# Both mixers: the first gate projection stands inside the banded attention's loop, one token tile after the other in one PSUM bank, and its weights are loaded ahead of the modulation's

### What is the reference?

```python
def mixing_sublayer(h, w_in, b_forget, ret_norm, w_o_ret, w_o_fox, w_out):
    proj = h @ w_in
    rq, rk, rv, rg, fq, fk, fv, ff, gate_r, gate_f = split_cols(proj)
    ret = retention_chunkwise(rope(to_heads(rq, RET_HEADS)), rope(to_heads(rk, RET_HEADS)), to_heads(rv, RET_HEADS))
    ...
    y_ret = (jax.nn.silu(rg) * ret) @ w_o_ret
    log_f = jax.nn.log_sigmoid((ff + b_forget).astype(jnp.float32))
    fox = forgetting_attention(to_heads(fq, FOX_HEADS), to_heads(fk, FOX_HEADS), to_heads(fv, FOX_HEADS),
                               log_f.transpose(0, 2, 1))
    y_fox = from_heads(fox) @ w_o_fox
    merged = jax.nn.sigmoid(gate_r) * y_ret + jax.nn.sigmoid(gate_f) * y_fox
    return merged @ w_out
...
    mod_l = (silu_c @ w_ada[i] + b_ada[i])[:, None, :]
```

### What does the change do?

On PE, gr0's matmuls are made by a generator, `early_gate`, token tile by token tile in bank 4: tile 0 in iterations 0 to 3 (two row blocks, that is six matmuls, in each), tile 1 in iterations 9 and 10 (four row blocks, twelve matmuls, in each). Bank 4 leaves the attention's rotation, which has four banks now. ACT splits gr0's p0 with rg's parts and p1 to p3 in the retention loop; DVE makes the four low halves in steps 0 to 3 of that loop. ACT copies each tile's result out (iterations 4 and 10) and takes the sigmoid later, in place. SP loads gr0's two chunks right behind rg's, before ada0.

```diff
+        EARLY = (2, 2, 2, 2, 0, 0, 0, 0, 0, 4, 4)
...
 pe_mix
+            def early_gate(mine):
+                for t in range(2):
+                    bank[f"{s} gr0 {t}"] = 4
+                    pe_free(q, 4)
+                    for m in mine:
...
+                        q.wait_ge(*lo_done.at(m))
+                        for j in range(kk):
...
+                            e.matmul(o, h, hi[:, j, :], start=r == 0, stop=False)
+                            e.matmul(o, h, lo[:, j, :], start=False, stop=False)
+                            x = e.matmul(o, ll, hi[:, j, :], start=False, stop=r == 7)
...
+                            if t and j == kk - 1:
+                                pe.also(f"used {m}")
+                            yield
+                    freed[4] = [(act, f"{s} gr0 kept {t}")]
...
-            rot = Banks([4, 0, 1, 2, 3])
+            rot = Banks([0, 1, 2, 3])
+            early = early_gate([m for k0 in (0, 4) for m in plan(f"{s} gr0", w, k0, 4, OFF["gr"], 512, gain)])
...
+                for _ in range(EARLY[i]):
+                    next(early)
...
-                    pe_proj(e, q, f"{s} {go}{h}", w, OFF[go] + 512 * h, 512, XTh, XTl, [0, 1], bb, gain)
...
+                    if h or go == "gf":
...
+                        pe_proj(e, q, f"{s} {go}{h}", w, OFF[go] + 512 * h, 512, XTh, XTl, [0, 1], bb, gain)
 act_mix
-            parts_of("rg")
+            hi_parts(e, q, of[f"{s} rg"][0])
+            hi_parts(e, q, of[f"{s} rg"][0])
...
             for h in range(5):
+                hi_parts(e, q, of[f"{s} gr0"][0], 1)
                 next(fill, None)
...
+                if i in (4, 10):
+                    t = 0 if i == 4 else 1
+                    q.wait_ge(*pe.at(f"{s} gr0 {t}"))
+                    q.wait_ge(*pe.at(f"{s} ret 3"))
+                    e.activation(half_of(m_q, t), PS[4][:, :], ACT.Copy, scale=rs[t]).then_inc(
+                        *act.up(f"{s} gr0 kept {t}"))
...
+                        if h == 0 and go == "gr":
+                            q.wait_ge(*act.at(f"{s} gr0 kept {t}"))
+                            e.activation(half_of(m_q, t), half_of(m_q, t), ACT.Sigmoid).then_inc(
+                                *act.up(f"{s} gr0 sig {t}"))
+                            continue
 dve_mix
-            parts_of("rg")
+            lo_parts(e, q, of[f"{s} rg"][0])
+            lo_parts(e, q, of[f"{s} rg"][0])
...
                 if h in (1, 2):
                     decay_spread(h - 1)
+                lo_parts(e, q, of[f"{s} gr0"][0], 1)
                 next(fill, None)
...
-                            e.tensor_tensor(m, m_p[t], y, ALU.mult).then_inc(*dve.up(f"{s} gr{h} gated {t}"))
+                            e.tensor_tensor(m, m_p[t] if h else half_of(m_q, t), y, ALU.mult).then_inc(
+                                *dve.up(f"{s} gr{h} gated {t}"))
 sp_mix
-            for name in ("rq", "rk", "rv", "fv", "ff", "fq", "fk", "rg"):
+            for name in ("rq", "rk", "rv", "fv", "ff", "fq", "fk", "rg", "gr0"):
```

More of the change, by code:

```diff
@@ L862, in pe_mix @@
             pe_norm(e, q, s, rot)
+            def early_gate(mine):
[3 more added lines that the diff above has]
+                    for m in mine:
+                        n, k, kk = parts[m]
+                        hi, lo = halves_at(m)
+                        q.wait_ge(*lo_done.at(m))
+                        for j in range(kk):
+                            r = chunks[n][1] + k + j
+                            h, ll, o = tile(XTh, t)[:, r, :], tile(XTl, t)[:, r, :], PS[4][:, :]
+                            e.matmul(o, h, hi[:, j, :], start=r == 0, stop=False)
+                            e.matmul(o, h, lo[:, j, :], start=False, stop=False)
+                            x = e.matmul(o, ll, hi[:, j, :], start=False, stop=r == 7)
+                            if r == 7:
+                                x.then_inc(*pe.up(f"{s} gr0 {t}"))
+                            elif t and j == kk - 1:
+                                x.then_inc(*pe.up())
+                            if t and j == kk - 1:
+                                pe.also(f"used {m}")
+                            yield
+                    freed[4] = [(act, f"{s} gr0 kept {t}")]
             def project(name, ncol=512):
@@ L1015, in pe_mix @@
                 pass
+            for _ in early:
+                pass
             for h in range(2):
                 for wo, go, (xh, xl), name in (("w_o_ret", "gr", RT, "rT"), ("w_o_fox", "gf", FT, "fT")):
-                    bb = [pe_bank(q, f"{s} {go}{h} {t}", rot) for t in range(2)]
-                    pe_proj(e, q, f"{s} {go}{h}", w, OFF[go] + 512 * h, 512, XTh, XTl, [0, 1], bb, gain)
-                    for t in range(2):
-                        freed[bb[t]] = [(act, f"{s} {go}{h} sig {t}")]
+                    if h or go == "gf":
+                        bb = [pe_bank(q, f"{s} {go}{h} {t}", rot) for t in range(2)]
+                        pe_proj(e, q, f"{s} {go}{h}", w, OFF[go] + 512 * h, 512, XTh, XTl, [0, 1], bb, gain)
+                        for t in range(2):
+                            freed[bb[t]] = [(act, f"{s} {go}{h} sig {t}")]
                     if h == 0 and go == "gf":
@@ L1140, in act_mix @@
                 for wo, go in (("w_o_ret", "gr"), ("w_o_fox", "gf")):
-                    parts_of(f"{go}{h}")
+                    if h or go == "gf":
+                        parts_of(f"{go}{h}")
                     if h == 0 and go == "gf":
@@ L1144, in act_mix @@
                     for t in range(2):
+                        if h == 0 and go == "gr":
[3 more added lines that the diff above has]
+                            continue
                         q.wait_ge(*pe.at(f"{s} {go}{h} {t}"))
-                        if go == "gr":
-                            q.wait_ge(*(dve.at(f"{s} gr0 gated {t}") if h else pe.at(f"{s} pT 7")))
+                        if go == "gf":
+                            q.wait_ge(*(dve.at(f"{s} merged 0{t}") if h else dve.at(f"{s} fT {t} lo")))
                         else:
-                            q.wait_ge(*(dve.at(f"{s} merged 0{t}") if h else dve.at(f"{s} fT {t} lo")))
+                            q.wait_ge(*pe.at(f"{s} pT 7"))
                         e.activation((m_p if go == "gr" else m_ab)[t], PS[bank[f"{s} {go}{h} {t}"]][:, :], ACT.Sigmoid,
@@ L1372, in sp_mix @@
                 for name in ("gr", "w_o_ret", "gf", "w_o_fox"):
-                    for m in of[f"{s} {name}{h}"]:
-                        load_chunks(e, q, m)
+                    if h or name != "gr":
+                        for m in of[f"{s} {name}{h}"]:
+                            load_chunks(e, q, m)
             for h in range(2):
```

### What did one profiled run look like?

The page is one execution under the profiler, slowest core; times in us unless marked ns, Lnnn a source line. Parts: engine busy times, 40 slices in busy tenths (PEclk is TensorE's granted clock), DMA queues, the critical chain, the costliest instruction groups (busy, mean ns, idle before and its releaser), DMA issues. The chain is left out here.

```text
span 2445.4 us, 29408 instructions
## 1 busy us (share of the span) xinstructions
PE 2297.8 (94%) x11510; PEld 1823.2 (75%) x11510; DVE 1639.2 (67%) x2432; ACT 1324.2 (54%) x2024; POOL 246.2 (10%) x214
## 2 busy tenths in 40 slices
PE   8999999999999999999989988999988997999996
PEld 7887767888788776788876666777766855778882
DVE  5556455655555645565564777898987467889995
ACT  6555544655555544465534623777763352677870
POOL 0001000000000100000003710111114000110110
PEclk9999999999999999999999998999999998999998
DMA  7765585576676558558641038999993334799995
GB/s 274 258 223 175 206 303 167 186 257 218 213 258 224 190 205 290 167 192 309 237 141 37 1 138 287 375 361 368 351 333 121 122 138 155 275 351 354 352 372 201
DMA packets 177123, 573.78 MB, mean 235 GB/s; under 512 B 20037, under 2 KB 28677, under 8 KB 145232
## 3 DMA queue, kind: packets, MB, share of 16 engines
q1 hardware_dynamic: 152544, 501.93, 57.9%
q10 hardware_dynamic: 13776, 51.58, 5.4%
q0 software_dynamic: 10656, 18.29, 2.1%
HBM read 538.69 MB, written 53.58 MB: 242 GB/s over the span
## 5 line engine op out<-in xcount | busy, mean ns | idle before, releaser
L326 DVE TENSOR_TENSOR LO<-RAW,HI 128x1024 fp32r<-128x1024 f32 x558 | 659.2, 1220 | 214.1 <-ACT HI L312 212.9
L312 ACT ACTIVATE HI<-RAW 128x1024 fp32r<-128x1024 f32 x558 | 569.2, 1055 | 376.9 <-PE PS L386 189.9
L384 PE MATMUL PS<-HI,FR 128*128 128x512 f32 (+1 forms) x1776 | 687.7, 387 | 16.3 <-DVE FR L459 6.9
L386 PE MATMUL PS<-HI,FR 128*128 128x512 f32 (+1 forms) x1776 | 679.6, 383 | 0.0
L385 PE MATMUL PS<-LO,FR 128*128 128x512 f32 (+1 forms) x1776 | 678.9, 382 | 0.0
L312 ACT ACTIVATE HI<-RAW,SM 128x512 fp32r<-128x512 f32 (+2 forms) x576 | 360.7, 681 | 278.2 <-PE PS L386 148.4
L328 DVE SCALAR_TENSOR_TENSOR LO<-RAW,SM,HI 128x512 fp32r<-128x512 f32 (+2 forms) x576 | 378.6, 709 | 173.2 <-ACT HI L312 172.9
L384 PEld LDWEIGHTS PS<-HI,FR 128*128 128x128 f32 x1776 | 335.0, 189 | 87.8 <-DVE LO L326 12.3
L386 PEld LDWEIGHTS PS<-HI,FR 128*128 128x128 f32 x1776 | 334.5, 188 | 65.9
L385 PEld LDWEIGHTS PS<-LO,FR 128*128 128x128 f32 x1776 | 335.1, 189 | 62.0
L459 DVE TENSOR_TENSOR FR<-PS,FR 128x512 fp32r<-128x512 f32 x224 | 143.6, 674 | 130.9 <-ACT FR L455 130.7
(11 more groups left out here) (382 smaller groups left out, 2396.0 us busy)
## 6 DMA issues: line engine op xcount, KB each, us to landing
RAW<-in_w_ffn_in SPq DMA_DIRECT2D x88, 1024.0 KB
RAW<-in_w_gate SPq DMA_DIRECT2D x68, 1024.0 KB, 10.5
RAW<-in_w_up SPq DMA_DIRECT2D x68, 1024.0 KB, 10.7
RAW<-in_w_down SPq DMA_DIRECT2D x64, 1024.0 KB
RAW<-in_w_ada SPq DMA_DIRECT2D x48, 1024.0 KB
RAW<-in_w_ffn_out SPq DMA_DIRECT2D x44, 1024.0 KB
RAW<-in_w_in SPq DMA_DIRECT2D x44, 1024.0 KB
YD<-CN ACTq DMA_DIRECT2D x32, 1024.0 KB, 5.4
```

Of the source, the lines that this page charges most:

```text
L312: e.activation(HI[:, i % NSPLIT, c], raw_of(j)[:, c], ACT.Copy, scale=1.0 if g is None else g).then_inc(*hi_done.up())
L326: e.tensor_tensor(LO[:, i % NSPLIT, c], raw_of(j)[:, c], hi, ALU.subtract).then_inc(*lo_done.up())
L384: e.matmul(o, h, hi[:, j, :], start=first and k + j == 0, stop=False)
L386: x = e.matmul(o, ll, hi[:, j, :], start=False, stop=end)
```

### How fast was the old version?

| what | value |
|---|---|
| time, median of 3 runs (lowest, highest) | 2445.28 us (2441.39, 2450.47) |
| span of the profiled execution | 2445.4 us |
| busy in the span: PE | 2297.8 us, 94% |
| busy: DVE, ACT, POOL | 67%, 54%, 10% |
| DMA moved, mean rate | 573.78 MB, 235 GB/s |
| mean granted TensorE clock | 0.984 of full speed |

### Did it help?

New time over old: 1.0138, so slower.

The changed kernel takes **2477.91 us** (median of four runs, 2475.95 to 2484.71), the kernel before on the same chip 2447.74 (four runs, 2441.39 to 2450.47): a ratio of 1.0138, 95% interval 1.0119 to 1.0156. That is slower by more than 0.5%, as forecast (2477, range 2462 to 2491).

What follows compares the result with a forecast made beforehand. PE was taken as the bound, in flight 94% of the span. Mix0 14.4 us plus 1.7 for the clock is 16.1, mix1 15.5, together +31.6 on 2445.4: 2477 us, range 2462 to 2491.

Steps and rivals of the forecast that it cites:

- The late loads: Mix0's retention loop: PE waits 6.3 us for ada2 and 5.7 us for ada3, each issued behind a gr0 low half.
- The order of events: Retention loop: p1's low half, ada2, last head's scores, their decay, p3's low half, ada3, then ada4 to ada8.
- The low clock: Behind both load waits PE at 1.2 GHz: +1.7 us after the first, 0 (up to 1.7) after the second.
- the signs: Trace checks: two waits of 6 us, ada2/ada3 issues 8 us apart, iteration 2 17 to 19 later, 2 us copy wait.
- the 8.3 of the working: Mix0's retention loop: SP issues ada2 at 299.7 and ada3 at 308.0 in the step-by-step times.
- The low clock stays: Rival: half clock from first wait to iteration 2, 22.7 us in mix0, 22.1 in mix1, 2490 us; chance 9%.
- The end of the loop: Iterations 9 and 10, twelve gr0 matmuls each: iteration 9 grows by 3.0 us (4.8 in place of 1.8), iteration 10 by 2.7.
- The sum: Both mixers: mix0 +16.1 us, mix1 +15.5, together +31.6 on a span of 2445.4, giving 2477 us.
- the 2.2 us wait of the earlier trace rows: Mix1 before the change: PE's wait for DVE's copy, followed by granted clock 0.57 over 4 us, priced at 1.7 us.

Runs made afterwards that it cites:

- experiments 1, 2 and 4: On the change: 1, gr0's matmuls back behind the loop, 2474.97 us; 2, p3's low half before last head's scores, 2463.14; 4, all gr0 halves before retention loop, 2441.39.
- experiment 3: The change plus 24 and 22 unused matmuls on PE ahead of the ada2 and ada3 fills: 2482.18 us, ratio to before 1.0139.
- experiment 5: DVE's copy of the transposed pair ahead of a low half in iteration 8: kernel before 2442.11 us, the change 2473.65, the change with early gr0 halves 2439.31.
- p3_first: The change with DVE making p3's low half in retention step 2, ahead of the last head's scores: 2463.14 us in one run.
- spin: The same kernel as experiment 3, the change with unused matmuls added during the two long waits: 2482.18 us.
- halves_early_again: Second measurement of the change with all gr0 halves made before the retention loop: 2443.90 us (twelve runs), ratio to before 0.9986.
- loads_first: The change with gr0's matmuls back behind the loop and five banks, early loads and halves kept: 2474.97 us in one run.

### Why was the prediction right?

**The late loads: right, to half a microsecond each.** Counted from fk's transposes, p1's low half was to end at 9.0 us and ended at 8.9; ada2 was to start at 13.4 and started at 13.8, as PE starts 4.9 us after the low half's end in both cases and not 4.4. The waits are 6.4 and 5.6 against 6.3 and 5.7. The order of events is the forecast's in every link, and experiments 1, 2 and 4 each cut one: the loads alone are enough for the loss, DVE's order makes the second wait, early halves take away both.

**The low clock: right in kind, partly right in price.** It came with both waits. The first cost 1.6 us of the 1.7 said (experiment 3). The second was on no chain, as said: behind it PE still waited 0.67 us for ada6. With the two, iteration 2 was to start at 40.1 us from fk's transposes (38.4, and 1.7 for the clock) and did at 40.5. What the forecast didn't say is that the clock's loss and the loads' pace cover each other: at full clock the loads behind would have set the pace, so taking the low clock away gives only 0.7 us. Nor was it carried through to the signs: SP's issues of ada2 and ada3 were to stand some 8 us apart and stand 10.4 apart, which is the 8.3 of the working, 1.6 of low clock and 0.5 of slower load. Iteration 2 starts 19.2 us later after the retention loop's start than before, at the upper edge of the 17 to 19 there.

**"The low clock stays": fell.** Only the two bursts behind the long waits ran at 0.50. The waits of 0.67 and 0.91 us between ada5 and ada8 didn't bring it down. The Trainium skill (TensorE: Matmul & The Clock Gate, section "HAM oscillation — how this bites in real kernels") tells of a kernel with bursts of about 2 us between DMA waits of about 3 to 5 us, in which every burst starts at half clock. The trace agrees for the two bursts behind 6.4 and 5.6 us. The short waits here aren't the page's case, so the rival carried its rule too far when it let the low level hold over them. A low clock over the whole piece is possible even so, and need not cost more. In mix1 of the change with the copy first (experiment 5) it held from the first burst to the second, with a stretch of 92.2 us against mix0's 92.8:

```profile
928.00:944.00 16.00, 9.61 (x40) 4.42 (x40) 1.94 (x4) 1.22 (x1) 0.00 (x0) 0.50 0.54 217
```

**The end of the loop: right.** Between the start of gr0's twelve matmuls in iteration 9 and that of the last product 4.8 us were to pass, and 4.65 did:

```profile
363.23 0.48 PE L878 MATMUL PS<-HI,FR 128*128 128x512 f32 x1
...
367.88 1.10 PE L1032 MATMUL PS<-SC 128*128 128x64 f32 x8 [1.64 <-DVE SC L1339]
```

```profile
365.99 1.23 DVE L326 TENSOR_TENSOR LO<-RAW,HI 128x1024 fp32r<-128x1024 f32 x1 [3.53 <-ACT HI L312]
367.14 0.68 DVE L1339 COPY SC<-PS 128x512 f32<-128x512 f32 x1
```

ACT's high half runs from 364.90 to 365.96, released by the sixth matmul, and the low half and the copy follow as the forecast has them. The parts differ and nearly cancel: from the first matmul to the high half it is 1.7 us for the 1.4 said, from there to the low half 1.1 for 1.3, on to the copy 1.2 for 1.4, and on to PE 0.7 as said. So the wait of 1.6 us is a new one that happens to have the size of the old: DVE is idle for 3.53 us ahead of it, where before the low half itself stood in the way. From iteration 2 to the transposes ahead of w_o_fox0 the change is 3.9 us shorter than before (53.9 for 57.8), where 3.3 was said.

**The sum: 1.4 us over by the medians, 2.2 by the stretches, and for a reason.** Mix0 was to cost 16.1 and cost 15.9: up to iteration 2 it was 19.8 for the 19.4 said, and the 0.6 us more that came back behind it hid the difference. Mix1 was to cost 15.5 and cost 13.5: the forecast counted the low clock that the change adds in mix1 but not the one that it takes away there, behind the 2.2 us wait of the earlier trace rows, 1.7 us by the forecast's own price and 1.6 by the stretches. With the wait at 1.6 the change's mix1 has no dip at that place. The working had both rows and used them only as a price; this is the step that was missed. That the dip stayed away is in part luck, since the same wait has one in three of ten cases (last section). 31.6 said against 30.2 by the medians, and that 2477 stands so near 2477.9 owes something to the kernel before having been 2.5 us slower in these runs than in the three that the forecast was made from.

### What carries over to other kernels?

A load that goes forward in the list is only as early as the release of its buffer, and it hands its buffer on to a later load: ask for each load behind it which engine's list must be worked off before it may go out. A split or conversion that frees a buffer doesn't belong behind work that itself waits for an earlier load of the same row; make it where its engine is idle, or one late load makes the next one late. And when a change takes a wait away, take the low clock behind that wait into the sum as well.

### What did the runs show of the hardware that was not expected?

- The granted clock rose while PE had nothing to do: 0.50 from 306 to 312, 1.00 from 313 to 315 with PE idle in all of it, and 0.50 again from 316, ahead of the burst at 317.77. So the level in the middle of a wait doesn't tell at which one the burst behind it starts.
- The same wait of 1.64 us for the copy behind gr0's twelve matmuls stands in ten mixers of the profiles. It was followed by a low clock in three of them (mix1 of p3_first and of spin, mix0 of halves_early_again), and the rest of the stretch was 1.6 us longer each time (29.2 for 27.6 us). Of four waits of 0.85 us in that place without the twelve matmuls, one was (mix1 of loads_first). So how long a wait of this size is doesn't tell whether the clock falls; executions differ there.
- A 1 MB load that went out after a standstill took 4.9 us from the buffer's release to PE's start, in both mixers' two cases alike. ada2 went out alone; ada3 had three more loads issued within 1.4 us behind it, and took no longer for that. Behind each other PE had them every 2.5 to 3.2 us in the run with added matmuls.
